# Two cache pages in one buffer of double width, each on 64 partitions in rows of 4 KB

**Trace summary.** The page is one execution under the profiler, slowest core; times in us unless marked ns, Lnnn a source line. Parts: engine busy times, 40 slices in busy tenths (PEclk is TensorE's granted clock), DMA queues, the critical chain, the costliest instruction groups (busy, mean ns, idle before and its releaser), DMA issues. The chain is left out here.

```text
span 5272.7 us, 75390 instructions
## 1 busy us (share of the span) xinstructions
PE 4577.2 (87%) x30371; PEld 2886.6 (55%) x30371; DVE 2302.8 (44%) x3241; ACT 1088.5 (21%) x1971; POOL 313.4 (6%) x443
## 2 busy tenths in 40 slices
PE   8997987777679899999978999677786989999997
PEld 5564333344345466665645645377773546666564
DVE  4797566399610433221022212577886142223102
ACT  1201543344330122220010010122221022222000
POOL 0000000400260000000000000121220000000000
PEclk9998988898879899999989969799997989999998
DMA  2011000599852011111101211511213201111111
GB/s 94 25 40 52 1 0 1 173 373 342 289 168 73 24 40 36 36 47 36 33 17 65 97 49 63 168 38 43 59 35 144 69 28 36 36 40 43 36 33 44
DMA packets 443158, 398.72 MB, mean 76 GB/s; under 512 B 75709, under 2 KB 361957, under 8 KB 438454
## 3 DMA queue, kind: packets, MB, share of 16 engines
q1 hardware_dynamic: 412130, 345.13, 20.6%
q10 hardware_dynamic: 21016, 32.80, 1.8%
q0 software_dynamic: 9728, 16.80, 1.1%
HBM read 341.43 MB, written 53.06 MB: 75 GB/s over the span
## 5 line engine op out<-in xcount | busy, mean ns | idle before, releaser
L2136 PE MATMUL fup_acc<-h,w_up_first 128*128 128x352 f32 x2112 | 635.5, 461 | 28.4 <-ACTq L2143 28.4
L2136 PE MATMUL fup_acc<-h,fup_w 128*128 128x352 f32 x2112 | 632.0, 459 | 0.0
L2136 PEld LDWEIGHTS fup_acc<-h,w_up_first 128*128 128x128 f32 x2112 | 403.0, 191 | 255.1 <-ACTq L2143 30.5
L2136 PEld LDWEIGHTS fup_acc<-h,fup_w 128*128 128x128 f32 x2112 | 401.3, 190 | 223.5
L2179 DVE TENSOR_SCALAR fup_c<-fup_u,taps 128x1072 f32<-128x1072 f32 x88 | 73.7, 837 | 850.9 <-ACT last_u L2156 850.9
L2020 PE MATMUL fdown_acc<-hidden,fdown_w 128*128 128x352 f32 x1056 | 314.5, 460 | 2.4 <-DVE h L1939 2.4
L2020 PE MATMUL fdown_acc<-hidden,w_down_first 128*128 128x352 f32 x1056 | 316.5, 462 | 0.0
L2149 ACT ACTIVATE fup_u<-fup_acc 128x704 f32<-128x704 f32 x88 | 66.7, 758 | 973.2 <-PE fup_acc L2136 973.2
L2020 PEld LDWEIGHTS fdown_acc<-hidden,w_down_first 128*128 128x128 f32 x1056 | 201.6, 191 | 115.3 <-issue 5.8
L313 PE MATMUL proj_acc<-hT,oT 128*128 128x352 f32 x864 | 258.6, 463 | 6.2 <-SPq L287 6.2
L2020 PEld LDWEIGHTS fdown_acc<-hidden,fdown_w 128*128 128x128 f32 x1056 | 200.0, 190 | 116.4 <-issue 3.4
(11 more groups left out here) (585 smaller groups left out, 6913.8 us busy)
## 6 DMA issues: line engine op xcount, KB each, us to landing
scores<-in_cache_sb_k SPq DMA_DIRECT2D x128, 256.0 KB, 5.7
qb<-in_cache_sb_k SPq DMA_DIRECT2D x128, 256.0 KB, 5.8
qi<-in_cache_sb_v SPq DMA_DIRECT2D x128, 256.0 KB, 5.6
ka<-in_cache_sb_v SPq DMA_DIRECT2D x128, 256.0 KB, 5.8
w_up_first<-in_ffn_w_up SPq DMA_DIRECT2D x44, 512.0 KB, 3.7
fup_w<-in_ffn_w_up SPq DMA_DIRECT2D x44, 512.0 KB, 3.8
w_down_first<-in_ffn_w_down SPq DMA_DIRECT2D x8, 1408.0 KB, 7.0
fdown_w<-in_ffn_w_down SPq DMA_DIRECT2D x8, 1408.0 KB, 7.1
```

The source lines that it names most:

```text
L2136: last = pe.matmul(acc[u][:, c, 0:CW], w[u][:, k, :], hT[:, k, c * CW:(c + 1) * CW], start=(k == 0), stop=(k == KD - 1))
```

**Old kernel.**

| | us |
|---|---|
| median of 3 runs | 5261.46 (5260.79 to 5278.66) |
| the profiled execution | 5274.3, span 5272.7 |
| TensorE / VectorE / ScalarE busy over the span | 4577.2 / 2302.8 / 1088.5 |
| VectorE `MAX8` (L1220) and `MATCH_REPLACE8` (L1223), 32 each | 141.1 and 140.8 |
| ScalarE copies of turned keys (L1133), 248 | 128.6 |
| TensorE clock over the span, of full speed | 0.916 |

**Computes.**

```python
def gather_pages(cache, layer, page_table):
    g = cache[layer, page_table]
    return g.reshape((g.shape[0], g.shape[1] * g.shape[2]) + g.shape[3:])

def stick_breaking(q, k, v, q_pos, k_pos):
    z = jnp.einsum('bqhd,blhd->bhql', q, k).astype(jnp.float32) * (D_HEAD ** -0.5)
    mask = (k_pos[None, :] < q_pos[:, None])[None, None]
    log_beta = jax.nn.log_sigmoid(z)
    log_keep = jnp.where(mask, log_beta - z, 0.0)
    after = lax.cumsum(log_keep, axis=3, reverse=True) - log_keep
    w = jnp.where(mask, jnp.exp(log_beta + after), 0.0)
    return jnp.einsum('bhql,blhd->bqhd', w.astype(v.dtype), v)
```

**Change tried.** A slot now holds two pages: one on partitions 0 to 63, the other on 64 to 127. A partition takes two neighbouring tokens of its page, which are 4 KB in a row in memory, instead of one token of 2 KB. There are still 16 pages in each ring, now in 8 slots, and one DMA a page. The transpose of the first half of a slot yields even tokens and that of the second half odd ones, so ScalarE writes `kT` with a stride of two, and the weights are read with a stride of two when they are transposed. A pair has one semaphore, and a value slot is free after its odd tokens were multiplied. The pages of a pair are the two pages of one sample in a step.

```diff
+STEP_PAIRS = STEP_PAGES // 2
 def step_key_slot(A, own, i):
-    return own[:, i, :] if i < STEP_PAGES // 2 else half_columns(A.qb, i - STEP_PAGES // 2)
+    half = STEP_PAIRS // 2
+    return own[:, 2 * i:2 * i + 2, :].rearrange("p e n -> p (e n)") if i < half else A.qb[:, i - half, 0:1024]
+
+def load_page_pair(eng, slot, cache, numbers, done):
+    for u, number in enumerate(numbers):
+        rows = slice(u * DH, (u + 1) * DH)
+        eng.dma_start(slot[rows, :], cache[bass.ds(number, 1)].rearrange("o (k e) n -> (o k) (e n)", e=2)).then_inc(done, 16)
...
-            def load_k(t):
-                if t >= KR:
-                    sp.wait_ge(turned, t - KR + 1)
-                sp.dma_start(kring(t % KR), kc[bass.ds(number, 1)].rearrange("o p n -> p (o n)")).then_inc(k_in[t % KR], 16)
+            def load_k(q):
+                pages = pair_numbers(k_numbers, q)
+                if q >= RING:
+                    sp.wait_ge(turned, 2 * (q - RING) + 2)
+                load_page_pair(sp, kring(q % RING), kc, pages, k_in[q % RING])
+            def load_v(q):
+                pages = pair_numbers(v_numbers, q)
+                if q >= RING:
+                    past = q - RING
+                    sp.wait_ge(valued, past // PAIRS * PP + PAIRS + past % PAIRS + 1)
+                load_page_pair(sp, vring(q % RING), vc, pages, v_in[q % RING])
...
-                        last = pe.transpose(tp[t % 3][:, f * P:(f + 1) * P], kring(t % KR)[:, f * P:(f + 1) * P], K.ident[:, :])
+                        last = pe.transpose(tp[t % 3][:, f * P:(f + 1) * P], kring(q % RING)[:, at + f * P:at + (f + 1) * P], K.ident[:, :])
...
-                    last = pe.transpose(wtp[0:w, u:u + P], wgt[:, j % 2, u:u + w], K.ident[:, :])
+                    for e in range(CP):
+                        last = pe.transpose(wtp[:, e * P:(e + 1) * P], wgt[:, j % 2, e::CP], K.ident[:, :])
...
-                for u in range(CP):
+                for e in range(CP):
                     for b in range(4):
-                        pe.wait_ge(v_in[t % VR], 16 * (t // VR + 1))
-                        last = pe.matmul(o[half][b * ROWS:(b + 1) * ROWS, :], wT[:, j % 2, u, b * ROWS:(b + 1) * ROWS], vring(t % VR),
-                                         start=False, stop=c == 0 and u == CP - 1, skip_group_check=True)
+                        q = p * PAIRS + b
+                        pe.wait_ge(v_in[q % RING], 32 * (q // RING + 1))
+                        last = pe.matmul(o[half][b * ROWS:(b + 1) * ROWS, :], wT[:, j % 2, e, b * ROWS:(b + 1) * ROWS],
+                                         vring(q % RING)[:, e * 512:(e + 1) * 512], start=False, stop=c == 0 and e == CP - 1, skip_group_check=True)
...
-                    act.activation(kT[:, p % 2, :, i % 4, (i // 4) * P:(i // 4 + 1) * P], tp[t % 3][:, :].rearrange("p (f n) -> p f n", f=HP),
+                    act.activation(kT[:, p % 2, :, i // 2, i % 2::2], tp[t % 3][:, :].rearrange("p (f n) -> p f n", f=HP),
```

More of the change, by code:

```diff
@@ L905, in ask_step_keys @@
         numbers = page_numbers(nc, eng, K.pages_steps[0], 4 * NPG - 8 - t0, 8, kc.shape[0])
-        for i, number in enumerate(numbers):
-            eng.dma_start(step_key_slot(A, own, t0 + i), kc[bass.ds(number, 1)].rearrange("o p n -> p (o n)")).then_inc(arrived[t0 + i], 16)
+        for b in range(4):
+            i = t0 // 2 + b
+            load_page_pair(eng, step_key_slot(A, own, i), kc, (numbers[b], numbers[4 + b]), arrived[i])
 def ask_unit_keys(nc, eng, K, A, I, arrived):
@@ L925, in stage_stick_sample @@
     PP = 4 * CP
-    KR, VR = 16, 16
+    PAIRS = PP // 2
+    RING = STEP_PAIRS
     ROWS = 32
@@ L935, in stage_stick_sample @@
     paged = [j for j, st in enumerate(steps) if st[1] is not None]
-    n_pages = NB * NPG
+    n_pairs = NB * NPG // 2
     with Stage(nc, "sstick") as s:
-        def prompt_half(t, i):
-            return t[:, i // 2, i % 2 * 512:i % 2 * 512 + 512]
         def kring(i):
-            return own[:, i, :] if i < KR // 2 else prompt_half(A.qb, i - KR // 2)
+            return step_key_slot(A, own, i)
         def vring(i):
-            return prompt_half(A.qi, i) if i < VR // 2 else prompt_half(A.ka, i - VR // 2)
+            return A.qi[:, i, 0:1024] if i < RING // 2 else A.ka[:, i - RING // 2, 0:1024]
         kT = s.sb("kT", [P, 2, HP, 4, CK])
@@ L967, in stage_stick_sample @@
         s.sems += k_in
-        v_in = [s.sem(f"v_in{i}") for i in range(VR)]
+        v_in = [s.sem(f"v_in{i}") for i in range(RING)]
         block = s.block()
@@ L982, in numbers, with pair_numbers @@
                 return page_numbers(nc, sp, K.pages_steps[half], c * PP, PP, n_pool)
-            def load_k(t):
-                if t % PP == 0:
-                    k_numbers[t // PP] = numbers(t // PP)
-                if t >= KR:
-                    sp.wait_ge(turned, t - KR + 1)
-                number = k_numbers[t // PP][t % PP]
-                sp.dma_start(kring(t % KR), kc[bass.ds(number, 1)].rearrange("o p n -> p (o n)")).then_inc(k_in[t % KR], 16)
[L992 to L1003, removed]
+            def pair_numbers(kept, q):
+                if q % PAIRS == 0:
+                    kept[q // PAIRS] = numbers(q // PAIRS)
+                return kept[q // PAIRS][q % PAIRS], kept[q // PAIRS][PAIRS + q % PAIRS]
+            def load_k(q):
[9 more added lines that the diff above has]
+                load_page_pair(sp, vring(q % RING), vc, pages, v_in[q % RING])
+            for q in range(n_pairs):
+                if q + RING < n_pairs:
+                    load_k(q + RING)
+                load_v(q)
             ask_unit_keys(nc, sp, K, A, I, next_in)
@@ L1021, in turn_pages @@
                     t = p * PP + i
-                    pe.wait_ge(k_in[t % KR], 16 * (t // KR + 1))
+                    q, at = t // 2, t % 2 * 512
+                    if t % 2 == 0:
+                        pe.wait_ge(k_in[q % RING], 32 * (q // RING + 1))
                     if t >= 3:
@@ L1053, in turn_weights @@
                     pe.wait_ge(wt_ready, j)
-                for u in range(0, n, P):
-                    w = min(P, n - u)
-                    last = pe.transpose(wtp[0:w, u:u + P], wgt[:, j % 2, u:u + w], K.ident[:, :])
+                if steps[j][1] is None:
+                    last = pe.transpose(wtp[0:n, 0:P], wgt[:, j % 2, 0:n], K.ident[:, :])
+                else:
+                    for e in range(CP):
+                        last = pe.transpose(wtp[:, e * P:(e + 1) * P], wgt[:, j % 2, e::CP], K.ident[:, :])
                 last.then_inc(w_turned, 1)
@@ L1066, in values @@
                 p = paged.index(j)
-                for u in range(CP):
+                for e in range(CP):
                     for b in range(4):
-                        t = p * PP + u * 4 + b
-                        pe.wait_ge(v_in[t % VR], 16 * (t // VR + 1))
-                        last = pe.matmul(o[half][b * ROWS:(b + 1) * ROWS, :], wT[:, j % 2, u, b * ROWS:(b + 1) * ROWS], vring(t % VR),
-                                         start=False, stop=c == 0 and u == CP - 1, skip_group_check=True)
+                        q = p * PAIRS + b
+                        pe.wait_ge(v_in[q % RING], 32 * (q // RING + 1))
+                        last = pe.matmul(o[half][b * ROWS:(b + 1) * ROWS, :], wT[:, j % 2, e, b * ROWS:(b + 1) * ROWS],
+                                         vring(q % RING)[:, e * 512:(e + 1) * 512], start=False, stop=c == 0 and e == CP - 1, skip_group_check=True)
                         last.then_inc(valued, 1)
@@ L1132, in _ @@
                             act.wait_ge(scored, paged[p - 2] + 1)
-                        act.activation(kT[:, p % 2, :, i % 4, (i // 4) * P:(i // 4 + 1) * P],
+                        act.activation(kT[:, p % 2, :, i // 2, i % 2::2],
                                        tp[t % 3][:, :].rearrange("p (f n) -> p f n", f=HP), ACT.Copy).then_inc(kt_ready, 1)
@@ L3436, in build @@
             A.score = A.vtok[0:NS, :, :].rearrange("p t n -> p (t n)")
-            K.step_keys_in = [nc.alloc_semaphore(f"step_keys_in{i}") for i in range(STEP_PAGES)]
+            K.step_keys_in = [nc.alloc_semaphore(f"step_keys_in{i}") for i in range(STEP_PAIRS)]
             K.unit_keys_in = [nc.alloc_semaphore(f"unit_keys_in{i}") for i in range(UNITS_AHEAD)]
```

**Predicted.** VectorE was taken to set the pace before the change; loads to 64 partitions at about 270 GB/s would then make a step 15.6 us, adding 32 x 4.4 = 140 us to 5260, for 5400 us, range 5250 to 5560.

**Effect.** The kernel now needs 2.8% more time.

The changed kernel takes 5408.49 us (median, 5396.33 to 5428.44) against 5261.12 before, a ratio of 1.028 with a 95% interval of 1.0239 to 1.032. Its profiled execution took 5428.4 us, span 5426.8, 154.1 more than the one before. The stage ends later by nearly all of that.

A forecast was written before the change was run, and what follows sets the result against it.

The forecast's parts named there:

- VectorE bounds the stage before the change: In the stage that changes, VectorE sets the pace at 11.20 us a step; the DMA is close behind at 374 GB/s.
- The strided copies and the later release of value slots lie in slack: ScalarE copies and value slots: no cost, since SyncE already waits 43.9 us for value slots and VectorE does not notice.
- Half the partitions take half the rate: Page loads to 64 partitions: at 193 GB/s a step needs 21.7 us, 336 us more over 32 steps, bound 5600.
- The estimate of about 270 GB/s: Page loads: engines may drift apart and write both halves at once in part, giving 15.6 us a step.
- The sum: Over the 32 steps of the changed stage: 32 x 4.4 = 140 us more.
- The change alters no number of DMAs: Page loads: byte count and number of DMAs stay, rows of 4 KB halve the packets.
- The other side: Page loads keep both halves busy at 375 GB/s or more, VectorE keeps 11.20 us, time stays 5260; chance of same 0.38.
- the 208 that these two figures make: Page loads at the skill's 196 GB/s and 6% gain for two DMAs: by 208 the time would be near 5550.

**Why the prediction was right, and where its sum was off.**

The main cause: each page load writes 64 neighbouring partitions, and a stream of such loads, lower half and upper half by turns, runs at about 240 GB/s for most of the stage, where loads to all 128 partitions showed about 388 in most slices. At that rate a step's 16 pages, 4.19 MB, took 17.27 us where VectorE needs 11.20. With the page loads alone put back to all 128 partitions, and every other part of the change kept, the kernel took 5273.3 us beside 5271.18 before (ratio 0.9988, interval 0.9966 to 1.001). With the change as it stands it took 5408.49 beside 5261.12. With each page on every other partition, still 64 of them in rows of 4 KB, it took 5284.74; with 64 neighbouring partitions and rows of 2 KB, 5420.9. So neither the number of partitions nor the length of the rows is the cause, but which 64 a load writes.

- VectorE bounds the stage before the change, with the transfers close behind: this held. A step was 11.20 us of VectorE without a gap, and 16 pages of 256 KB in it need 374 GB/s. So faster transfers had little to give, and transfers below 374 GB/s for long set the time. Afterwards a typical step took 17.27 us, 243 GB/s, with VectorE waiting for 6.02 us of it.
- The strided copies and the later release of value slots lie in slack: this held. ScalarE's copy of a page of keys grew from 596 to 621 ns, and with all of this in place but loads to 128 partitions the time did not change.
- Half the partitions take half the rate, 193 GB/s, as the bound: too low. The slices of the first steps show 229 to 250 GB/s, about 0.6 of the full rate. The rows that it was read from were weak evidence: 128 KB to 64 partitions in 3.0 us and 256 KB to 128 in 2.9 are times of landing, and 64 KB loads to 128 partitions took 2.2 us as well, so most of such a time does not depend on the size. The direction was right, the size was not in them.
- The estimate of about 270 GB/s, because the engines drift apart: too high. No row gave the 270; it was a choice between the bound and the full rate, and that it came near is luck in part. The mean from 1015 to 1560 us was 246 GB/s, the ends of the stage included; slices rise from 249 to 355 GB/s in the end of the first half of the stage and fall back to about 235 when the queue has run dry. A step took 16.4 us on average instead of the 15.6 foreseen, 256 GB/s for its 16 pages.
- The sum: 32 times 4.4 us, 140 us, was forecast; from VectorE's `MAX8` in the first of the 32 steps to the one in the last are now 507.1 us instead of 358.5, 148.6 more, which is 31 times 4.8. The step before, with the gaps at the turn of the halves, was 11.6 us on average instead of 11.20, which made up for about half of what the lower rate added. The median moved by 147.4 us.
- The change alters no number of DMAs, and the sum has no term for issuing them: incomplete. SyncE took 469 ns to issue a load where it took 333 before. With transfers at 240 GB/s this is hidden. With the pages put on every other partition SyncE's 16 issues of a step took 12.03 us, more than VectorE's 11.20.
- The other side, both halves kept busy together at 375 GB/s and no change in the time, did not come about; the best slices of 4 us reached 355.

The Trainium skill ("SBUF — State Buffer", "Door 1: The DMA port swizzle" and "Can I just issue two DMAs to hit both halves?") says that partitions 0 to 63 reach 8 of the 16 ports by which DMA writes, that 64 to 127 reach the other 8, and that two loads, one to each half, bring only 6% over a single one; for a 1 MiB load to partitions 0 to 63 it has 196 GB/s. The trace agrees in kind: 229 to 250 GB/s instead of the 208 that these two figures make, as an estimate, and up to 355 for some microseconds, which a fixed 6% would not allow. By that page's formula partitions 0, 2, 4 to 126 reach all 16 ports; the loads to every other partition moved 343 GB/s, which agrees as far as it goes.

What stays open: that the DMA engines go in and out of step was argued from the rates and not shown. With every other partition the loads moved 343 GB/s, against 365 to 368 with 128 partitions, because by the rows of its queue SyncE issued no faster; how fast such loads can go is not shown. No block of 64 partitions that takes in parts of both halves was run.

**What to carry to other kernels.**

Let every load span all 128 partitions; two loads side by side, one to each half, are not the same as one to the whole, even when the queue is full of both. If only 64 partitions are to be written, choose them from both halves (every other one brought at least 343 GB/s, a block of 64 at one end about 240; no other choice was run). And look at which engine has no gap before making another faster: here the transfers could gain almost nothing and lose a lot, because VectorE held the pace with 374 of about 388 GB/s already in use.

**What the runs showed of the hardware that was not expected.**

- The rate of a stream of loads of one form is not constant: 249 climbing to 355 GB/s over 80 us, then 210 in a slice that was partly idle, and about 235 after it.
- How long SyncE takes to issue a load depends on the load's form, at 256 KB each: 333 ns for 128 partitions in rows of 2 KB, 469 for 64 neighbouring partitions in rows of 4 KB, 475 for every other partition, and 599 for 64 neighbouring partitions in two rows of 2 KB. Loads into `qb` in these four kernels, in this order (ns min/median/max):

```profile
L990 SPq DMA_DIRECT2D qb<-in_cache_sb_k x120: 332/333/1318, 1032.9 to 1371.0; - x120
L909 SPq DMA_DIRECT2D qb<-in_cache_sb_k x128: 468/469/1451, 1009.8 to 1512.4; - x128
L908 SPq DMA_DIRECT2D qb<-in_cache_sb_k x128: 474/475/1240, 1004.0 to 1381.0; - x128
L909 SPq DMA_DIRECT2D qb<-in_cache_sb_k x128: 598/599/1508, 1014.9 to 1505.9; - x128
```

- A TensorE weight load whose source is read with a stride of two is slower. The turned weights took 146 ns a load before and 206 ns with the stride, in the run with the loads put back to 128 partitions; the granted clock was 0.93 over this stretch in both. Lines by form for both, 1015 to 1400 us, the kernel before first:

```profile
L1056 PEld LDWEIGHTS sstick_wtp<-ident,sstick_wgt 128*128 128x128 f32 x64 | 6.7, 146 | 49.7 <-ACT sstick_wgt L1120 42.2 <-issue 7.5
```

```profile
L1071 PEld LDWEIGHTS sstick_wtp<-ident,sstick_wgt 128*128 128x128 f32 x64 | 10.0, 206 | 48.5 <-ACT sstick_wgt L1135 41.8 <-issue 6.7
```

- TensorE was slower where it waited more. In the kernel after the granted clock is 0.70, 0.88 and 0.78 in the three 50 us windows that start at 1085, 1285 and 1385 us; in the steps from 1040 to 1195 us before it was 0.95. Between 1090 and 1097 us TensorE waited twice for key pages, 2.18 and 2.36 us, and from 1095 to 1100 us the granted clock was 0.50, the lower of its two levels, 1.2 GHz. Over the stage the value matmuls took 829 (`qi`) and 899 ns (`ka`) on average, where they took 606 and 659 before. The transfers paced the step, so no run shows a cost of this by itself.
